# First modulation and first four projections taken feature block by feature block, attention gates early

## What was changed

- The pieces of the first modulation are cut by feature block: piece k holds scale1 and shift1 of block k. They are loaded in turn with slab k of the stream, which now holds block k of the first four tiles (dt, B, C, xs) side by side. Seven piece buffers instead of eight.
- For each block TensorE sums the piece, turns the two rows into columns by products with a column of picks, and takes the eleven products of the block before in two parts around the turning.
- h is made in one pass from the normed x by a scale and a shift, instead of a scaled x and a shift.
- The squares of x are summed by TensorE one by one instead of being added on VectorE first.
- Two attention gate tiles (ga 0, 1) come in the opening; the others move forward so that all eight are early instead of six. The second xs tile stands ahead of the transposes of the scan's first step.

```diff
-EARLY_IN_SCAN = {0: (0,), 2: (1,), PAIRS - 1: (2, 3)}
+FIRST = (("dt",), ("B", 0), ("C", 0), ("xs", 0))
+EARLY_IN_OPENING = (0, 1)
+EARLY_IN_SCAN = {0: (2,), 2: (3,), PAIRS - 1: (4, 5)}
 LATE_ROUND = tuple(range(1, PPG))
-EARLY_IN_QK = {("q", QT - 3): 4, ("q", QT - 1): 5}
-N_EARLY = 6
+EARLY_IN_QK = {("q", QT - 3): 6, ("q", QT - 1): 7}
+N_EARLY = KT
+PIECES = KT - 1
+SUMS_KEPT_AT = KT - 2
...
-    tile(("dt",), KT)
-    tile(("B", 0), KT)
-    tile(("C", 0), KT)
-    tile(("xs", 0), KT)
+    for j, name in enumerate(FIRST):
+        tiles[name] = (len(tiles), (KT - 1) * BPS + j, 1)
+    for k in range(KT):
+        order.append((("first", k), BPS))
+    at = KT * BPS
     tile(("z", 0), KT)
+    for m in EARLY_IN_OPENING:
+        tile(("ga", m), KT)
...
-            for p in range(KT):
-                sp.dma_start(piece[p][:, :, :], d["ada"][p].rearrange("p (k n) -> p k n", k=2)).then_inc(ada_in[p], 16)
-                if p == KT // 2:
-                    sp.dma_start(raw[0][:, :], d["ws"][0]).then_inc(w_in[0], 16)
-            for s in range(1, RAW_RING):
-                sp.dma_start(raw[s][:, :], d["ws"][s]).then_inc(w_in[s], 16)
-            sp.dma_start(tbc[:, :], d["tb"].partition_broadcast(P)).then_inc(s_rates, 16)
+            for k in range(KT):
+                if k >= RAW_RING:
+                    sp.wait_ge(lo_done, k - RAW_RING + 1)
+                sp.dma_start(raw[k % RAW_RING][:, :], d["ws"][k]).then_inc(w_in[k % RAW_RING], 16)
+                if k >= PIECES:
+                    sp.wait_ge(mod_sum, k - PIECES + 1)
+                sp.dma_start(piece[k % PIECES][:, :, :], d["ada"][k].rearrange("p (k n) -> p k n", k=KT)).then_inc(ada_in[k], 16)
+                if k == KT // 2:
+                    sp.dma_start(tbc[:, :], d["tb"].partition_broadcast(P)).then_inc(s_rates, 16)
...
-            def fold_low(n):
-
-                b = n % RING
-                halves = [buf[:, :].rearrange("p (k two f) -> p k two f", two=2, f=FOLDED) for buf in (raw[n % RAW_RING], whi[b])]
+            def first_low(n):
+
+                b, full = n % RING, raw[n % RAW_RING]
                 pool.wait_ge(hi_done, n + 1)
-                nc.gpsimd.tensor_tensor(halves[1][:, :, 1, :], halves[0][:, :, 1, :], r32(halves[1][:, :, 0, :]), ALU.subtract)\
+                nc.gpsimd.tensor_tensor(whi[b][:, FOLDED:P], full[:, FOLDED:P], r32(whi[b][:, 0:FOLDED]), ALU.subtract)
+                nc.gpsimd.tensor_tensor(wlo[b][:, P:SLAB], full[:, P:SLAB], r32(whi[b][:, P:SLAB]), ALU.subtract)\
...
-            keep_mod_rows(0)
-            for q in range(N_PARTS):
-                keep_mod_rows(q + 1)
-                if q == 0:
-                    hi_upto(0)
-                act.wait_ge(mod1_ready, q + 2)
-                for k in range(q * PART_KT, (q + 1) * PART_KT):
-                    act.wait_ge(nfull, k + 1)
-                    A(aH[:, k, :], xF[:, k, :], ACT.Identity, bias=modc[:, k:k + 1]).then_inc(hiA, 1)
-                if q + 2 == N_PARTS:
-                    hi_upto(1)
-            hi_upto(3)
+            for k in range(KT):
+                hi_upto(k)
+                act.wait_ge(mod_sum, k + 1)
+                A(mod_rows, MOD_ROWS[:, 0:2 * P], ACT.Copy).then_inc(mod_kept, 1)
+                act.wait_ge(mod1_ready, k + 1)
+                act.wait_ge(nfull, k + 1)
+                A(aH[:, k, :], xF[:, k, :], ACT.Identity, scale=gain1[:, k:k + 1], bias=modc[:, k:k + 1]).then_inc(hiA, 1)
...
+            def sum_piece(k):
+
+
+                pe.wait_ge(ada_in[k], 16)
+                if k:
+                    pe.wait_ge(mod_kept, k)
+                per = KT // SUM_GROUPS
+                for kk in range(per):
+                    for g in range(SUM_GROUPS):
+                        r, kb = slice(g * P // SUM_GROUPS, (g + 1) * P // SUM_GROUPS), g * per + kk
+                        ins = mm(MOD_ROWS[r, 0:2 * P], csl[:, kb:kb + 1].broadcast_to([P, P // SUM_GROUPS]),
+                                 piece[k % PIECES][:, kb, :], start=(kk == 0), stop=(kk == per - 1))
                 ins.then_inc(mod_sum, 1)
 
-            def turn_scale():
-                pe.wait_ge(mod_kept, 1)
-                for b in range(ROW_W // P):
-                    ins = nc.tensor.transpose(SCALE_TURNED[:, b * P:(b + 1) * P], scale_rows[:, b * P:(b + 1) * P], ident)
+            def turn_piece(k):
+                pe.wait_ge(mod_kept, k + 1)
+                if k:
+                    pe.wait_ge(mod1_ready, k)
+                for half in range(2):
+                    ins = mm(MOD_COLS[:, 2 * k + half:2 * k + half + 1], mod_rows[:, half * P:(half + 1) * P], pick[:, :],
+                             start=True, stop=True)
                 ins.then_inc(mod_turned, 1)
 
-            def turn_shift(q):
-                pe.wait_ge(mod_kept, q + 2)
-                if q:
-                    pe.wait_ge(mod1_ready, q)
-                nc.tensor.transpose(shift_turned[q], shift_rows[q], ident).then_inc(mod_turned, 1)
+            def first_products(k):
+
+
+                b, last = k % RING, k + 1 == KT
+                w = [slice(j * P, (j + 1) * P) for j in range(BPS)]
+
+                def high(j, buf):
+                    mm(gb(FIRST[j])[:, :], buf[b][:, w[j]], in_a(k), start=(k == 0 and buf is whi), stop=False)
+
+                def low(j):
+                    ins = mm(gb(FIRST[j])[:, :], whi[b][:, w[j]], in_a_lo(k), start=False, stop=last)
+                    if last:
+                        ins.then_inc(gemm_done, 1)
+                    elif j + 1 == BPS:
+                        ins.then_inc(first_used, 1)
+
+                pe.wait_ge(lo_done, k + 1)
+                pe.wait_ge(hiA, k + 1)
+                high(0, whi)
+                high(1, whi)
+                high(1, wlo)
+                yield
+                high(2, whi)
+                if not last:
+                    high(2, wlo)
+                    high(3, whi)
+                    high(3, wlo)
+                pe.wait_ge(rdyA, k + 1)
+                low(0)
+                if last:
+                    high(2, wlo)
+                    high(3, whi)
+                    high(3, wlo)
+                for j in range(1, BPS):
+                    low(j)
+                yield
 
             pe.wait_ge(s_in, 48)
-            keep_clock(gb(("dt",)), 24)
+            keep_clock(gb(("dt",)), 30)
+            for k in range(KT):
+                stat("n1", k)
+                keep_clock(gb(("dt",)), 1)
             pe.wait_ge(c_ready, 1)
-            scale_piece(0)
-            keep_clock(gb(("dt",)), 6)
-            pe.wait_ge(n1_added, KT - 1)
-            sum_squares(sq_sum, True, True).then_inc(stat_mm, 1)
-            scale_piece(1)
+            pe.wait_ge(vec_prep, 2)
+            rows("n1")
             keep_clock(gb(("dt",)), 4)
-            rows("n1")
-            scale_piece(2)
-            keep_clock(gb(("dt",)), 5)
-            scale_piece(3)
-            keep_clock(gb(("dt",)), 3)
-            turn_scale()
-            keep_clock(gb(("dt",)), 3)
-
-            dt_blocks = enumerate(weights(("dt",)))
-
-            def dt_products(count):
-                for _ in range(count):
-                    k, (b, o) = next(dt_blocks)
-                    pe.wait_ge(rdyA, k + 1)
-                    mm(gb(("dt",))[:, :], whi[b][:, o:o + P], in_a(k), start=(k == 0), stop=False)
-                    ins = mm(gb(("dt",))[:, :], whi[b][:, o:o + P], in_a_lo(k), start=False, stop=(k == KT - 1))
-                return ins
-
-            shift_part(0)
-            keep_clock(gb(("dt",)), 3)
-            turn_shift(0)
-            keep_clock(gb(("dt",)), 4)
-            shift_part(1)
-            keep_clock(gb(("dt",)), 3)
-            turn_shift(1)
-            keep_clock(gb(("dt",)), 2)
-            shift_part(2)
-            dt_products(1)
-            turn_shift(2)
-            shift_part(3)
-            dt_products(1)
-            turn_shift(3)
-            dt_products(KT - 2).then_inc(gemm_done, 1)
+            before = None
+            for k in range(KT):
+                sum_piece(k)
+                if before:
+                    next(before)
+                else:
+                    keep_clock(gb(("dt",)), 3)
+                turn_piece(k)
+                if before:
+                    next(before)
+                else:
+                    keep_clock(gb(("dt",)), 4)
+                before = first_products(k)
+            next(before)
+            next(before)
             wait_evac(pe, ("dt",))
             pe.wait_ge(vec_prep, 2)
             for c in range(NCH):
                 ins = mm(XT[:, c * R2:(c + 1) * R2], dtF[:, c * P:(c + 1) * P], fold, start=True, stop=True)
             ins.then_inc(dt_turned, 1)
-            feature_tile(("B", 0), in_a, in_a_lo)
-            feature_tile(("C", 0), in_a, in_a_lo)
+            feature_tile(("z", 0), in_a, in_a_lo)
+            feature_tile(("ga", 0), in_a, in_a_lo)
 
...
+                if i == 0:
```

(159 more changed lines are left out.)

61 lines of the change are left out of this document (9 added, 52 removed).

## The program it belongs to

```python
mod = silu(c) @ w_ada[l] + b_ada[l]          # 1024 -> 6 * 1024
shift1, scale1, gate1, shift2, scale2, gate2 = split(mod, 6)
h = rms_norm(x, norm1_w[l]) * (1.0 + scale1) + shift1
proj = h @ w_in[l]
q, k, v, xBC, z, dt_raw, gates = split(proj, offsets)
...
# xBC: centred depthwise convolution and silu, then B, C, xs of a chunked scan in both directions
dt = softplus(dt_raw + dt_bias)
g_attn, g_ssd = sigmoid(gates[..., :1024]), sigmoid(gates[..., 1024:])
merged = g_attn * (attn @ w_attn_out[l]) + g_ssd * (ssd @ w_ssd_out[l])
x = x + gate1 * (merged @ w_o[l])
```

## Baseline

| what | value |
| --- | --- |
| time, median of 3 runs | 1562.3 us (1561.63 to 1562.94) |
| profiled execution | span 1564.1 us |
| TensorE matmul (PE) | 1534.6 us busy, 98% of the span |
| VectorE (DVE) | 1142.1 us, 73% |
| ScalarE (ACT) | 835.0 us, 53% |
| GpSimd (POOL) | 909.6 us, 58% |
| DMA | 171.34 MB, mean 110 GB/s; 320 GB/s in the first fortieth of the span |
| PE busy in the first fortieth | 7 tenths, granted clock 8 tenths; 9 tenths and more in nearly all others |

### Profiler output for the unedited kernel

The page is one execution under the profiler, slowest core; times in us unless marked ns, Lnnn a source line. Parts: engine busy times, 40 slices in busy tenths (PEclk is TensorE's granted clock), DMA queues, the critical chain, the costliest instruction groups (busy, mean ns, idle before and its releaser), DMA issues.

```text
span 1564.1 us, 23063 instructions
## 1 busy us (share of the span) xinstructions
PE 1534.6 (98%) x7983; PEld 1238.5 (79%) x7983; DVE 1142.1 (73%) x1588; ACT 835.0 (53%) x1552; POOL 909.6 (58%) x644
## 2 busy tenths in 40 slices
PE   7999999999999999999999999999999999999998
PEld 4788888888878756687777888888888888888887
DVE  3798888888729888488459888778768895567542
ACT  3676766756734587423344444444558665454442
POOL 0556666666745776555846767777753467532314
PEclk8999999999999999999999999999999999999999
DMA  8444334434332310177622333333423334322212
GB/s 320 125 128 129 114 116 142 122 108 135 106 96 68 83 32 1 71 246 249 216 67 78 99 92 105 108 109 108 114 82 81 95 104 119 91 65 68 67 41 82
DMA packets 77484, 171.34 MB, mean 110 GB/s; under 512 B 8320, under 2 KB 10752, under 8 KB 73920
## 3 DMA queue, kind: packets, MB, share of 16 engines
q1 hardware_dynamic: 70064, 133.09, 29.0%
q10 hardware_dynamic: 7312, 36.83, 6.7%
HBM read 167.67 MB, written 2.23 MB: 109 GB/s over the span
## 4 chain that ended last, share of the span: by engine, by line
PE 68%; DVE 12%; issue 8%; POOL 5%; DMA 1%; ACT 1%; ACTq 0%; POOLq 0%; DVEq 0%; SPq 0%
PE bank L1401 8%; PE bank L1403 8%; PE bank L1419 8%; PE bank L1402 8%; PE bank L1422 8%; PE bank L1420 8%; PE bank L1864 5%; POOL w_lo L716 4%; PE bank L1866 3%; DVE ada_acc L2150 2%; DVE rstd L2449 2%; PE bank L1757 1%; PE bank L2016 1%; PE bank L1695 1%; DMA w_raw<-ws 1%
## 5 line engine op out<-in xcount | busy, mean ns | idle before, releaser
L716 POOL TENSOR_TENSOR w_lo<-w_raw,w_hi 128x512 fp32r<-128x512 f32 x442 | 648.7, 1492 | 405.0 <-ACT w_hi L775 404.6
L775 ACT ACTIVATE w_hi<-w_raw 128x512 fp32r<-128x512 f32 x444 | 260.2, 624 | 124.2 <-DMA w_raw<-ws 102.4
L1401 PE MATMUL bank<-a_hi_and_lo,w_hi 128*128 128x512 f32 (+1 forms) x808 | 319.0, 395 | 2.4 <-ACT gates_early L840 1.2
L1403 PE MATMUL bank<-a_hi_and_lo,w_lo 128*128 128x512 f32 (+1 forms) x808 | 311.8, 386 | 0.0
L1402 PE MATMUL bank<-a_hi_and_lo,w_hi 128*128 128x512 f32 (+1 forms) x808 | 311.4, 385 | 0.0
L1419 PE MATMUL bank<-b_hi,w_hi 128*128 128x512 f32 x536 | 210.2, 392 | 2.3 <-ACT tmp L1119 1.3
L1422 PE MATMUL bank<-b_lo,w_hi 128*128 128x512 f32 x536 | 209.3, 390 | 0.0
L1420 PE MATMUL bank<-b_hi,w_lo 128*128 128x512 f32 x536 | 209.0, 390 | 0.0
L1401 PEld LDWEIGHTS bank<-a_hi_and_lo,w_hi 128*128 128x128 f32 x808 | 151.9, 188 | 37.0 <-issue 4.4
L1402 PEld LDWEIGHTS bank<-a_hi_and_lo,w_hi 128*128 128x128 f32 x808 | 152.0, 188 | 31.1 <-issue 1.9
L1403 PEld LDWEIGHTS bank<-a_hi_and_lo,w_lo 128*128 128x128 f32 x808 | 151.7, 188 | 31.2
(11 more groups left out here) (441 smaller groups left out, 3182.7 us busy)
## 6 DMA issues: line engine op xcount, KB each, us to landing
w_raw<-ws SPq DMA_DIRECT2D x457, 256.0 KB, 2.7
cs_rows<-cs_scratch ACTq DMA_DIRECT2D x16, 1024.0 KB, 5.1
ada_piece<-ada ACTq DMA_DIRECT2D x16, 1024.0 KB, 5.7
ada_piece<-ada SPq DMA_DIRECT2D x8, 1024.0 KB, 17.2
x_stream<-x SPq DMA_DIRECT2D x2, 1024.0 KB, 8.9
x_stream<-x ACTq DMA_DIRECT2D x1, 2048.0 KB, 7.9
out<-x_stream SPq DMA_DIRECT2D x4, 256.0 KB, 2.8
out<-x_stream SPq DMA_DIRECT2D x8, 128.0 KB, 1.8
```

The costliest lines, as they stand in the source:

```text
L716: nc.gpsimd.tensor_tensor(wlo[b][:, :], full[:, :], r32(whi[b][:, :]), ALU.subtract)\
L775: A(whi[n % RING][:, :], full[:, :], ACT.Copy).then_inc(hi_done, 1)
L1401: mm(out, lh, rh, start=first, stop=False)
L1403: return mm(out, ll, rh, start=False, stop=last)
```

## Forecast, written ahead of the run

TensorE was taken to bound the kernel almost everywhere: opening tiles over at 58.2 us (24.1 + 20.2 + 12.6 + 1.3), 2.7 us earlier, plus 0.7 us of waiting gone, less 1 us at the scan; 1560.0 us, range 1555.5 to 1567.0.

## On the chip

Run time went up by 1.2%.

The changed kernel takes 1581.6 us (1580.44 to 1581.9) where the kernel before takes 1562.6 us: the ratio is 1.0116, 95% interval 1.0101 to 1.013, so it is 18.9 us slower. Forecast were 1560.0 us and a range up to 1567.0.

A forecast was written before the change was run, and what follows sets the result against it.

The forecast's parts named there:

- only move 11 us of work forward: Scan and late round: the two added early gates shift 11 us of TensorE work forward, with no change in time counted.
- the way to the other side: Opening: one-column sums don't hold the clock, 1.94 us each, rows 7 us later, about 1567 us; slower given 0.23.
- the 24.1 us forecast: Opening: time when the rows are ready, from which the sum to 58.2 us for the first four tiles starts.
- 24.44 us, as before: Opening: the old kernel is at full clock from 24.44 us; the new rows are ready near 24 us as before.
- The 0.7 us of waiting for the dt copy: Opening: TensorE's 0.7 us wait for the dt copy goes too, beside the 2.7 us.
- the 2.7: Opening: the first four tiles are over at 58.2 us instead of 60.9 us, 2.7 us earlier.
- the 44.35 us: Old opening: TensorE needs until 44.35 us for the modulation's rest and folded dt tile, then starts B.
- 1 us off for the uncovered states: Scan's first step: 1 us off for states left without cover and the decay matrix's kept or slightly longer wait.
- The x wait that the tile was to hide: Scan's first step: the second xs tile, now ahead of the transposes, hides a 0.9 us wait.
- the wait for the decay matrix: Placed at the scan's first step: the decay matrix's chain keeps or slightly lengthens its 1.8 us wait.
- The block costs: Opening: each block takes 4.1 us on TensorE; eight cost 12.6 us beside the tiles, the first some 1.3 us more.
- The load did not bound the new opening: Opening: a block of weights and piece, 1.31 MB, loads in 3.1 us, less than its 4.1 us on TensorE.

The follow-up runs named there:

- the second kernel: Changed kernel with the squares added on VectorE again and the adds of the later modulations cut to 512 columns: 1564.0 us, ratio 1.0003.

## Afterwards

### Why the prediction was wrong

**The main cause: two gates were moved out of a round that VectorE holds.** The prediction began with "TensorE bounds this kernel almost everywhere" and put the move at nothing: the added early gates "only move 11 us of work forward", as if TensorE would get those 11 us back later. It did not. The late round, which merges attention and scan into c, needs 13.2 us per tile on VectorE (two adds of the later modulations take 6.7 of them) and 11.1 us on TensorE once its gate is gone. Before, the two gates in its last two tiles filled TensorE's slack, and there was no wait for c. Now TensorE comes to the last block of c at 759 us and idles 8.9 us, and the eleven products behind it run at half clock, 2.2 us more. With only the adds cut to a quarter of their width (the rest of these sums left out) the changed kernel took 1569.6 us instead of 1581.6, 11.9 us less. The kernel before with all eight gates early and none of the new opening took 1570.2 us instead of 1562.5, with a wait of 9.1 us at the same place. The changed kernel with two gates put back into the round took 1575.8 us, 5.8 less. The prediction looked only at the opening and used no row of that round; VectorE's timeline shows the same 13.2 us step in the kernel before:

```profile
673.76 6.69 DVE L2150 SCALAR_TENSOR_TENSOR ada_acc<-ada_piece,small,ada_acc 128x2048 f32<-128x2048 f32 x2
686.97 6.69 DVE L2150 SCALAR_TENSOR_TENSOR ada_acc<-ada_piece,small,ada_acc 128x2048 f32<-128x2048 f32 x2
```

**The second cause: one-column sums of the squares on TensorE, and the clock in the opening.** The prediction took these eight sums (each eight instructions with one output column) at 0.97 us each, at full clock, and named half clock as the way to the other side: rows 7 us later. They started at full clock, but from 15 us on each took 1.71 us, and the granted clock was 0.50 to 24.4 us though TensorE was busy nearly throughout. With the squares added on VectorE and summed once, the time was 1573.6 us instead of 1581.6, 7.9 us less; the first piece sum started at 20.05 us instead of 25.47. So the risk was seen, but it was not made the likeliest case, and that its 7 us lie near 7.9 is luck. The sums ran sooner than forecast and only the last four were slow, so that the first piece sum came 1.4 us behind the 24.1 us forecast, not 7; the 7.9 us are the distance to another way of summing, which starts the pieces 4 us ahead of the forecast. Nor do the sums alone decide the clock. All three traced openings with one-column sums lost it (0.50, 0.59 and 0.65 in 15 to 24.4 us), but of three new openings with the squares on VectorE two kept it (1.00) and one did not (0.58).

**The baseline was misread.** The step "24.44 us, as before" compared the old opening at half clock (0.51 in that window) with the new one at full clock. The same old opening, in the run of the kernel before with eight early gates, kept its full clock and turned dt (the first products behind the first four tiles, or before the change behind dt alone) at 39.16 us, not 44.35:

```profile
39.16 1.10 PE L1628 MATMUL bank<-gates_early,M 128*128 128x64 f32 x8 [0.69 <-ACT M L859]
```

Against it the new opening at full clock, with the squares on VectorE (54.60 us less the 16.5 us of B, C and xs, so 38.1), gains 1.1 us, not 2.7. A gain was counted that was mostly the clock of one execution. The 0.7 us of waiting for the dt copy, which the prediction added to the 2.7, was counted twice: it lies ahead of the 44.35 us from which the 2.7 were worked out.

**The start of the scan.** With the second xs tile ahead of the transposes, the prediction took 1 us off for the uncovered states. The term was too small: from the turning of dt to the first y products, gates and tiles put aside, the changed kernel takes 5.4 us more in the traces. The order on ScalarE was missed: the copy of the transposed B tile stood behind sixteen biased copies (4.8 us), and TensorE waited 3.7 us for it and then ran at half clock. With that copy put first, and the squares on VectorE, the wait was gone and the kernel took 1570.5 us instead of 1573.6, a difference not clear of noise by itself. The x wait that the tile was to hide stayed at 1.0 us, and the wait for the decay matrix at 1.8 us, which in fact belongs to the scan's second step.

**What was right.** The block costs: 4.1 us were forecast, and the piece sums follow each other every 4.2 us (30.68, 34.87, 39.06 us in a run of the new opening at full clock). The load did not bound the new opening; no wait for a piece is among the traced ones. That nothing was removed from the first four tiles was right as well.

**The sum.** 11.9 and 7.9 us are 19.8 us, against a loss of 18.9. With both causes out of the way the new kernel took 1564.0 us where the kernel before took 1563.7 (ratio 0.9991 to 1.0014). The parts in the traces do not close as well: at full clock the opening by blocks gains 1.1 us, the scan's start costs some 5 us, and 1.6 us come back behind c, which would leave the new kernel 2 to 3 us slower. What makes up for them is open. How the low clock and the opening share out in the single executions is not settled either: the four to ten executions of each experiment lie 0.5 to 7.5 us apart.

### What to carry to other kernels

TensorE at 98% busy does not say that work can be moved freely: before taking work out of a round, compare the step of each engine in that round, and take it only where TensorE's is the longest after the move. Here VectorE's step of 13.2 us against 11.1 us on TensorE stood in the profile of before. When a cost depends on the clock, read the clock of the baseline's rows too, and compare either level with the same level. Put a copy that TensorE waits for ahead of long work on the same engine whose result is needed later.

### What the runs showed of the hardware

TensorE's clock fell while it was busy. In the changed kernel it ran sums of 128x1 outputs back to back from 11.2 us on, each with one wide product behind it; it was never idle over 0.4 us up to 24.4 us, and yet eight instructions took 0.95 us until 14.94 us and 1.71 us after. The Trainium skill (TensorE: Matmul & The Clock Gate, What's actually happening) puts the clock down to how busy the engine has been recently. The two levels are in this trace, 0.50 and 1.00; but here the engine was executing all the while, and its clock fell all the same, which the busy time in the profile gave no sign of.

The same opening was traced at either level. With the squares on VectorE TensorE idled 2.3 us ahead of the second group of clock products and kept the clock at 1.00; in the run with short adds as well it idled 2.9 us there, the clock in 15 to 24.4 us was 0.58, and dt was turned at 59.49 us instead of 54.60. That the idle time made the difference is not shown. The ten executions of the second kernel lie between 1559.8 and 1567.3 us.

```profile
16.15 3.02 PE L1519 MATMUL bank<-consts_bf 128*128 128x384 bf16 x10 [2.89 <-DVE square_sum L2200]
18.96 1.71 PE L1476 MATMUL bank<-consts,square_sum 128*128 128x1 f32 x8
```

The adds on VectorE take longer beside GpSimd. In the kernel before:

```profile
736.73 1.74 POOL L716 TENSOR_TENSOR w_lo<-w_raw,w_hi 128x512 fp32r<-128x512 f32 x1
738.01 1.00 DVE L2590 SCALAR_TENSOR_TENSOR c_lo<-tmp,c_hi 128x512 fp32r<-128x512 f32 x1 [0.70 <-ACT c_hi L1090]
738.93 2.34 DVE L2150 SCALAR_TENSOR_TENSOR ada_acc<-ada_piece,small,ada_acc 128x2048 f32<-128x2048 f32 x1
742.02 2.35 DVE L2150 SCALAR_TENSOR_TENSOR ada_acc<-ada_piece,small,ada_acc 128x2048 f32<-128x2048 f32 x1 [0.74 <-DMA ada_piece<-ada]
742.89 2.60 POOL L716 TENSOR_TENSOR w_lo<-w_raw,w_hi 128x512 fp32r<-128x512 f32 x1 [4.43 <-ACT w_hi L775]
...
772.53 1.30 POOL L716 TENSOR_TENSOR w_lo<-w_raw,w_hi 128x512 fp32r<-128x512 f32 x1
```

With GpSimd idle (738.93 us) one add takes 2.34 us; in the changed kernel a pair takes 6.69 us, 3.3 us each, while GpSimd splits weights. GpSimd's subtractions take 2.3 us each beside such a pair (two in 4.59 us), and 1.30 us with VectorE idle (772.53 us). The Trainium skill (SBUF — State Buffer, SBUF: two separate sides) says that a VectorE instruction with two SBUF inputs and a GpSimd instruction that reads SBUF exclude each other for a whole instruction. The trace agrees in kind: the add at 742.02 us, begun ahead of GpSimd, keeps its 2.35 us, and the subtraction begun beside it takes 2.60; in a pair beside two subtractions each add takes about 1.0 us more. So about 2 us of VectorE's 13.2 us step are GpSimd's doing (2 times 3.34 less 2.34); without them the step would be about 11.2 us, near TensorE's 11.1. That is an estimate from these rows, and no run took GpSimd's work away.
